# Reordered transfers in a decoder-layer kernel: w_out in page slots, output tiles between feed-forward tiles, eight page slots, a descriptor ring half as large

**Profiler page.** One profiled execution on the slowest core, in us unless ns is written; L12 is line 12 of the kernel. 1 busy time (PEld: TensorE's weight loads), 2 busy tenths in 40 slices (PEclk: granted clock), 3 DMA queues, 4 the chain that ended last, 5 costly groups with the idle time before them and its releaser, 6 DMA issues.

```text
span 2115.2 us, 32068 instructions; the slowest of 8 cores (2057.1 to 2115.2 us)
## 1 busy us (share of the span) xinstructions
PE 1606.0 (76%) x11334; PEld 790.9 (37%) x11334; DVE 772.1 (37%) x1880; ACT 663.1 (31%) x1140; POOL 330.1 (16%) x423
## 2 busy tenths in 40 slices
PE   0687865656577888877888877775569979999996
PEld 0343532334233344323433333332224434455542
DVE  0233311211114433253332332227864216822277
ACT  0435743434333445433433321112231211211111
POOL 2001222222221222212222222210001200000000
PEclk9978977877875777657998889887989999999998
DMA  9558697979795678756997889964458972343112
GB/s 156 161 129 139 120 168 130 171 119 177 124 159 115 131 137 161 119 97 122 153 171 140 153 138 175 162 124 153 139 153 156 198 141 61 113 92 66 30 60 100
DMA packets 95915, 281.01 MB, mean 133 GB/s; under 512 B 12400, under 2 KB 26128, under 8 KB 95760
## 3 DMA queue, kind: packets, MB, share of 16 engines
q0 software_dynamic: 56448, 205.04, 58.0%
q1 hardware_dynamic: 39312, 73.93, 11.1%
HBM read 445.32 MB, written 36.52 MB: 228 GB/s over the span
## 4 chain that ended last, share of the span: by engine, by line
PE 54%; DMA 18%; DVE 12%; issue 6%; ACT 4%; another core or an unknown queue 3%; SPq 2%; DVEq 1%; POOL 0%; ACTq 0%; POOLq 0%
PE ps L599 36%; DMA rp<-cpool,idx 8%; PE ps L759 6%; PE ps L779 5%; DMA r<-b_ada 3%; PE ps L704 3%; DMA wr<-wall 3%; PE ps L693 2%; DMA r<-xpT 2%; ACT r L986 2%; DVE bnst L1156 1%; SPq L1749 1%; DMA badaT<-b_adaT 1%; DVE r L1174 1%
## 5 line engine op out<-in xcount | busy, mean ns | idle before, releaser
L599 PE MATMUL ps<-r,wr 128*128 128x512 bf16 (+1 forms) x3360 | 749.8, 375 | 116.8 <-DVE r L1491 26.5
L599 PEld LDWEIGHTS ps<-r,wr 128*128 128x128 bf16 x3360 | 289.9, 102 | 467.3 <-issue 241.5
L1574 POOL DMA_INDIRECT rp<-cpool,idx x256 | 246.5, 963 | 851.8 <-PE ps L705 775.2
L986 ACT ACTIVATE r<-ps,biasD 128x512 bf16<-128x512 f32 (+1 forms) x320 | 195.0, 623 | 346.1 <-PE ps L759 279.0
L986 ACT ACTIVATE r<-ps,biasF 128x512 bf16<-128x512 f32 (+3 forms) x320 | 181.5, 624 | 260.4 <-PE ps L759 189.0
L759 PE MATMUL ps<-r 64*128 64x512 bf16 (+3 forms) x640 | 218.4, 415 | 56.3 <-ACT r L986 44.0
L779 PE MATMUL ps<-r 128*128 128x65 bf16 (+1 forms) x2176 | 213.2, 233 | 58.0 <-DVE r L1296 22.2
L779 PEld LDWEIGHTS ps<-r 128*128 128x128 bf16 x2176 | 154.5, 111 | 184.5 <-issue 146.3
L1599 POOL DMA_DIRECT2D wr<-wall x122 | 67.9, 564 | 756.9 <-PE ps L599 563.6
L599 PE MATMUL ps<-wr,r 128*128 128x256 bf16 (+1 forms) x800 | 157.6, 348 | 10.1 <-DMA wr<-wall 5.0
L1409 DVE TENSOR_TENSOR r<-ps,r 128x512 bf16<-128x512 f32 x88 | 60.5, 691 | 252.4 <-PE ps L599 241.6
(11 more groups left out here) (196 smaller groups left out, 1154.1 us busy)
## 6 DMA issues: line engine op xcount, KB each, us to landing
wr<-wall POOLq DMA_DIRECT2D x122, 512.0 KB
r<-xpT SPq DMA_DIRECT2D x32, 256.0 KB, 4.6
r<-xp SPq DMA_DIRECT2D x16, 512.0 KB, 4.3
zkeep<-r SPq DMA_DIRECT2D x16, 512.0 KB, 3.6
r<-zkeep SPq DMA_DIRECT2D x16, 512.0 KB, 3.9
yp<-r SPq DMA_DIRECT2D x16, 512.0 KB, 2.7
rp<-wall POOLq DMA_DIRECT2D x11, 512.0 KB, 28.3
kfp<-r SPq DMA_DIRECT2D x16, 256.0 KB
```

What stands on the lines that cost most here:

```text
L599: ins = pe.matmul(out, lhsT=l, rhs=r, start=(first and i == 0), stop=(last and i == len(pairs) - 1))
L986: act.activation(out=PT[s % NPT][:, j0 * 128:512], in_=ps("e", s)[:, 0:(4 - j0) * 128], func=AF.Exp, bias=b, scale=1.0).then_inc(*by_act.u ...
L1574: return pool.indirect_dma_start(out=out, out_offset=None, in_=table, in_offset=bass.IndirectOffsetOnAxis(ap=index, axis=0))
```

**Timings so far.**

| | before |
|---|---|
| median of 3 runs | 2137.51 us (2133.12 to 2139.52) |
| profiled execution | 2116.74 us; span 2115.2 us (core 3; the cores from 2057.1) |
| PE busy | 1606.0 us, 76% of the span |
| DVE / ACT / POOL busy | 772.1 / 663.1 / 330.1 us |
| chain that ended last | PE 54%, DMA 18%, DVE 12%, issue 6%, ACT 4% |
| software queue (pages, weights) | 205.04 MB, 58.0% of 16 engines |
| hardware queue (the rest) | 73.93 MB, 11.1% |

**Task.**

```python
shift1, scale1, gate1, shift2, scale2, gate2 = split(c @ w_ada + b_ada)      # c: one row per sequence
h  = x * (1 + scale1) + shift1
p  = h @ w_in          # FoX q,k,v, forget logits, Diff q,k,v, gates gA, gB
oA = forgetting attention, 8 heads x 64 (causal, bias c_t - c_s, c = cumsum(log sigmoid(f)))
oB = differential attention, 4 heads (q/k halves 64, v 128), headwise RMSNorm
m  = sigmoid(gA) * (oA @ w_branch_a) + sigmoid(gB) * (oB @ w_branch_b)
x  = LN(ALPHA * x + gate1 * (m @ w_out))
x  = LN(ALPHA * x + gate2 * SwiGLU(x * (1 + scale2) + shift2))
# x_prompt (8, 2048, 1024), x_sample (128, 8, 1024), D_FF 2816, page_size 128
# the sample part attends to 16 cached pages of each sequence, found by page_table, and to its 8 new tokens
# outputs: both x, and the new keys, values and forget values of both parts
```

**Change tried.**

- At the start, `badaT` and the first chunk of `xpT` are loaded right behind the conditions, ahead of the page table and the broadcasts; `xpT` gets eight buffers for four; VectorE and ScalarE make `modT` before the lambda of the Diff heads.
- The rows' bias has four buffers for two, loaded three ahead for one; eight of the sixteen "ada" rows move into the Diff attention.
- w_out is loaded once, into page slots 0 to 3, behind the last page. Before it passed twice through the weight slots.
- The five rows that output tiles need are loaded after the last page unit for at the first output step.
- "out" 10 to 17 stand behind "gu" 0 to 7 of the first half; the sample's tail moves from "gu" 1 to 8 to "gu" 8 to 15, and the down weights are queued from "gu" 15 for "gu" 10 on.

```diff
-NW, NP = 5, 7
+NW, NP = 5, 8
...
-    second = project("KB", 0, range(4)) + ada[4:8] + project("VB", 0, range(4)) + ada[8:12] + project("QB", 0, range(4)) + ada[12:]
+    second = project("KB", 0, range(4)) + ada[4:6] + project("VB", 0, range(4)) + ada[6:8] + project("QB", 0, range(4))
     plan += attention(0, 1, range(4), second)
-    plan += attention(1, 0, range(4), project("KB", 1, range(4)) + project("VB", 1, range(4)) + project("QB", 1, (0, 1)))
+    plan += attention(1, 0, range(4), ada[8:10] + project("KB", 1, range(4)) + ada[10:13] + project("VB", 1, range(4)) + ada[13:] + project("QB", 1, (0, 1)))
...
-    plan += [("out", t) for t in range(18)]
+    plan += [("out", t) for t in range(10)]
     for hf in range(2):
-        plan += [("gu", hf, f) for f in range(FC)]
+        for f in range(FC):
+            plan += [("gu", hf, f)] + ([("out", 10 + f)] if hf == 0 and f < 8 else [])
...
-    t0, t1 = at[plan.index(FIRST_UNIT)] + 8, at[plan.index(LAST_UNIT)]
+    t0, t1 = at[plan.index(FIRST_UNIT)] + 8, at[plan.index(LAST_UNIT)] - 22
...
-        if x[0] == "gu" and x[1] == 0 and x[2] >= 1 and x[2] <= 8:
-            out.append(("tail", x[2] - 1))
+        if x[0] == "gu" and x[1] == 0 and x[2] >= 8 and x[2] <= 15:
+            out.append(("tail", x[2] - 8))
...
-    if kind == "out" and x[1] < 16:
-        return [("WO", n) for n in range(4)]
...
-    nc = bass.Bass("TRN2", target_bir_lowering=False, dynamic_dma_scratch_size=8192)
+    nc = bass.Bass("TRN2", target_bir_lowering=False, dynamic_dma_scratch_size=4096)
...
-        ORDER.append((F0[10], 3, ("WD", x)))
+        ORDER.append((F0[15] + 1 + 3 * x, 3, ("WD", x)))
+    for n in range(4):
+        ORDER.append((uv[62] + 1, 3, ("WO", n)))
...
-        xin = [r4f[:, i * 512:(i + 1) * 512] for i in range(4)]
+        xin = [r4f[:, i * 512:(i + 1) * 512] for i in range(8)]
...
             def rows(b):
                 dve.wait_ge(filled, "rows", b)
-                dve.wait_ge(ba_got[b % 2], b)
-                if b >= 10:
-                    dve.wait_ge(mod_out[b % 2], b - 2)
-                dve.tensor_tensor(out=mrow[b % 2], in0=ps("rows", b)[0:NR, 0:256], in1=badab[b % 2], op=ALU.add).then_inc(*by_dve.up("rows", b))
+                dve.wait_ge(ba_got[b % 4], b)
+                dve.tensor_tensor(out=badab[b % 4], in0=ps("rows", b)[0:NR, 0:256], in1=badab[b % 4], op=ALU.add).then_inc(*by_dve.up("rows", b))
...
+            def load_out(n):
+                pool.wait_ge(filled, "page", max(p for p in range(256) if pslot(p) == WO_SLOT[n]))
+                pool.dma_start(out=page[WO_SLOT[n]], in_=block("WO", n)).then_inc(*wo_got[n].up("all", by=16))
...
+                if b == 15:
+                    sp.wait_ge(filled, "page", 255)
+                    sp.wait_ge(filled, "v", len(STEPS) - 1)
+                    for i in range(20, 24):
+                        sp.wait_ge(mod_out[i % 4], i)
+                    for dst, src in ((g1b, mod[0:1, G1:G1 + D]), (Gb, ln1g), (Bb, ln1b), (sc2b, mod[0:1, SC2:SC2 + D]), (sh2b, mod[0:1, SH2:SH2 + D])):
+                        sp.dma_start(out=dst, in_=every_row(src)).then_inc(*bc_got.up("all", by=16))
...
+            sp.dma_start(out=badaT[:, :], in_=b_adaT).then_inc(*bt_got.up("all", by=16))
+            load_xT(0)
+            sp.dma_start(out=xsn, in_=xsT.rearrange("(k p) t -> p k t", p=128)).then_inc(*xs_got.up("xsT", by=16))
...
-                    for b in (8, 9) if x[1] == 8 else (x[1] + 1,) if x[1] < 23 else ():
+                    for b in range(8, 12) if x[1] == 8 else (x[1] + 3,) if x[1] < 21 else ():
```

More of the change, by code:

```diff
@@ L272, in blocks @@
         return [("ABs", x[1] - 2)]
-    if kind == "tail" and x[1] == 6:
-        return [("WOs", n) for n in range(4)]
     return []
@@ L491, in build_program @@
         MB = r1d[:, 2432:2560]
-        mrow = [r1d[0:NR, 3072 + i * 256:3328 + i * 256] for i in range(2)]
-        badab = [r1d[0:NR, 3584 + i * 256:3840 + i * 256] for i in range(2)]
+        badab = [r1d[0:NR, 3072 + i * 256:3328 + i * 256] for i in range(4)]
         mfox = r1d[:, 0:512]; mdiff = r1d[:, 512:1024]; meye = r1d[:, 1024:1152].rearrange("p (q i) -> p q i", i=16)
@@ L510, in build_program @@
         xt = [r3f[:, i * 1024:(i + 1) * 1024] for i in range(4)]
-        g1b, Gb, Bb, sc2b = (r3f[:, 4096 + i * 1024:5120 + i * 1024] for i in range(4))
+        sc2b, sh2b = (r4f[:, i * 1024:(i + 1) * 1024] for i in range(2))
         h2bs = r3[:, 2 * 7168:2 * 7168 + 1024]; ltmps = [r3f[:, 6144 + i * 512:6656 + i * 512] for i in range(2)]; htmps = r3f[:, 5120:6144]
@@ L516, in build_program @@
         zt = [r3f[:, 5120 + i * 1024:6144 + i * 1024] for i in range(3)]
-        xin = [r4f[:, i * 512:(i + 1) * 512] for i in range(4)]
+        xin = [r4f[:, i * 512:(i + 1) * 512] for i in range(8)]
         stage = [r5f[:, i * 512:(i + 1) * 512] for i in range(4)]
-        xsn = r4f[:, 2048:3072].rearrange("p (k t) -> p k t", t=128); xst = r4f[:, 3072:4096].rearrange("p (k t) -> p k t", t=128)
         PT = [r4[:, i * 512:(i + 1) * 512] for i in range(NPT)]
@@ L531, in build_program @@
         page = [rp[:, i * 2048:(i + 1) * 2048] for i in range(NP)]
+        xsn = rp[:, 0:2048].bitcast(F32).rearrange("p (k t) -> p k t", t=128); xst = rp[:, 2048:4096].bitcast(F32).rearrange("p (k t) -> p k t", t=128)
         o = NP * 2048
@@ L538, in build_program @@
         oAs = rp[:, o:o + 1024]; sqs = rp[:, o + 1024:o + 2048].bitcast(F32)
+        g1b, Gb, Bb = (page[i].bitcast(F32) for i in range(4, 7))
+        WO_SLOT = (0, 1, 2, 3)
+        wo = [page[i].rearrange("p (k n) -> p k n", n=512) for i in WO_SLOT]
         wd = rp[:, 0:FC * 1024].rearrange("p (f d) -> p f d", d=1024)
@@ L550, in build_program @@
         page_got = [Count(nc, f"page_in_slot{i}") for i in range(NP)]
-        wd_got = Count(nc, "down_weights_landed")
-        consts = Count(nc, "constants_landed"); conds = Count(nc, "conditions_landed"); ptabs = Count(nc, "page_table_landed")
+        wd_got = Count(nc, "down_weights_landed"); wo_got = [Count(nc, f"out_weights_landed{i}") for i in range(4)]
+        consts = Count(nc, "constants_landed"); bt_got = Count(nc, "bada_columns_landed"); conds = Count(nc, "conditions_landed"); ptabs = Count(nc, "page_table_landed")
         wfa_got = Count(nc, "wfa_landed"); lg_got = Count(nc, "past_logf_landed")
-        x_got = [Count(nc, f"xT_in_slot{i}") for i in range(4)]; xs_got = Count(nc, "xsT_landed")
+        x_got = [Count(nc, f"xT_in_slot{i}") for i in range(8)]; xs_got = Count(nc, "xsT_landed")
         st_out = [Count(nc, f"stage_stored{i}") for i in range(4)]; lf_out = Count(nc, "logf_stored")
-        ba_got = [Count(nc, f"bada_in_slot{i}") for i in range(2)]; mod_out = [Count(nc, f"mod_stored{i}") for i in range(2)]
+        ba_got = [Count(nc, f"bada_in_slot{i}") for i in range(4)]; mod_out = [Count(nc, f"mod_stored{i}") for i in range(4)]
         o_got = Count(nc, "sample_o_moved"); g_out = [Count(nc, f"gate_stored{i}") for i in range(4)]; g_back = Count(nc, "gates_back")
@@ L561, in build_program @@
         y_out = [Count(nc, f"y_stored{i}") for i in range(3)]; ys_out = Count(nc, "ys_stored"); xs2_got = Count(nc, "xs_landed")
-        every = [filled, by_act, by_dve, by_pool, *w_got, *page_got, wd_got, consts, conds, ptabs, wfa_got, lg_got, *x_got, xs_got, *st_out,
+        every = [filled, by_act, by_dve, by_pool, *w_got, *page_got, wd_got, *wo_got, consts, bt_got, conds, ptabs, wfa_got, lg_got, *x_got, xs_got, *st_out,
                  lf_out, *ba_got, *mod_out, o_got, *g_out, g_back, *xt_got, *z_out, bc_got, bc2_got, bcs_got, bcf_got, *zt_got, *y_out,
@@ L592, in w256 @@
                 return weights(*x)[:, :].rearrange("p (k n) -> p k n", n=256)
-            def w512(*x):
-                return weights(*x)[:, :].rearrange("p (k n) -> p k n", n=512)
             def accumulate(out, pairs, first=True, last=True):
@@ L743, in tail @@
                     for h in range(2):
-                        ws = [w512("WOs", 2 * h + i) for i in range(2)]
+                        ws = [wo[2 * h + i] for i in range(2)]
                         p_ = fill(by_dve, "out", S, h)
@@ L835, in outproj @@
                     for h in range(2):
-                        ws = [w512("WO", 2 * h + i) for i in range(2)]
+                        ws = [wo[2 * h + i] for i in range(2)]
+                        for i in range(2):
+                            pe.wait_ge(wo_got[2 * h + i], "all")
                         if h == 0:
@@ L898, in h_by_features @@
                     i = c * 8 + k
-                    act.wait_ge(x_got[i % 4], c, k)
-                    act.activation(out=hT[:, k, c * 512:(c + 1) * 512], in_=xin[i % 4], func=AF.Identity, bias=modT[:, SH1 + k, 0:1],
+                    act.wait_ge(x_got[i % 8], c, k)
+                    act.activation(out=hT[:, k, c * 512:(c + 1) * 512], in_=xin[i % 8], func=AF.Identity, bias=modT[:, SH1 + k, 0:1],
```

(59 more changed lines are left out.)

**After the run.** Run time went down by 6.0%.

The changed kernel takes 2033.18 us (median of 4 runs, 1995.73 to 2064.48) against 2135.32 us (4 runs, 2122.74 to 2139.52) for the kernel before. The ratio is 0.9398 with a 95% interval of 0.9286 to 0.9509: 6% faster, 128 us of 2135.

A forecast was written before the change was run, and what follows sets the result against it. TensorE was taken to set the end almost everywhere, held up in four places; savings of 20 + 18 + 15 + 19, 72 us, from 2137.5 gave 2066 us, range 2030 to 2105.

The forecast's parts named there:

- a term that I had set to zero: Page gathers: the eighth page slot lets them run one further ahead, priced at nothing.
- The bias of the rows: Attention: loading b_ada three ahead takes most of VectorE's 54.8 us of waits away; a third counted, 18 us.
- The start: Kernel start: badaT and inputs first in the queue save some 13 us there, about 7 us later: 20 us.
- The output rows: Ahead of the first output tile: early load takes away VectorE's 18.4 us wait for rows of mod; 15 us counted.
- The output steps between gate-and-up tiles: Output stage: 8/18 of TensorE's 65.5 us LayerNorm waits, 29 us, less about 10 for later down weights: 19 us.
- The descriptor ring: Page stage: half-size ring holds back GpSimd's issues, 0.3 us on 389 transfers, 117 us, near 2183 us; slower given 0.04.

The follow-up runs named there:

- second run: The changed kernel run again with nothing edited, on the chip of two kernels with seven slots: 2046.32 us (1995.44 to 2140.65).

**Why the forecast was right in direction and too small.**

**The main cause was a term that I had set to zero.** The page buffers went from seven to eight, and I priced the eighth at nothing because I took it for one more page of depth on top of seven. A page unit uses four pages. With seven buffers the fourth page of a unit can be requested only when the first page of the unit just ahead has been used, with eight when the fourth page of the unit two back has. The traces show a lead of 8.9 us for the fourth page with seven buffers, and 21.0 us with eight; the other three had 21 to 24 us all along. With the eighth buffer undone alone the changed kernel took 2077.8 us for 2033.2; in the traces its last gate came 63.5 us later, 44 of them in the Diff attention, and its end 65 us later. TensorE's waits for pages rose from 55 to 111 us, and its busy time from 1547 to 1576 us (medians of the eight cores). So of some 112 us that the traces show between the two kernels, about 65 hang on the buffer. What the profile before offered for this was a wait of 57.5 us for pages, in sixteen pieces of up to 12.1 us, on its slowest core (60 to 1400 us), and I had not counted it:

```profile
PE ps L693 <- DMA rp<-cpool,idx: 57.5, 16, 12.1
```

**About half of it needs the new order.** In the kernel before, the buffer alone brought the fourth page's lead from 9.1 to 20.8 us and the last gate 30 us forward in the profile. In the timed runs it gave 25 us on cores 4 to 7 (2051 for 2076 us) and nothing on cores 0 to 3, so that the slowest core took 2131.1 us beside 2120.6. In the new order with all conditioning rows in the FoX attention it gave 41 us up to the last gate. Why the same lead is worth more there was not taken apart. Moving half of the conditioning rows out of the FoX attention was worth 22 to 29 us up to the last gate with eight buffers and 6 us with seven: with seven the FoX attention got 38 us shorter and the Diff attention, where half of the rows then stood, 30 us longer. With eight buffers the Diff attention took the rows for 15 us.

**The bias of the rows (18 us forecast).** I said that loading it three ahead takes most of the 54.8 us of VectorE's waits away, of which a third would show. The direction held and the reason did not: loaded one ahead again the kernel lost only 11 us, none of it in FoX attention, though VectorE then waited 90.9 us. With the rows' old place put back alone, FoX attention ended 44 us later, which is what it had gained: that came from rows that no longer stood there. A wait of VectorE of that size need not be one of TensorE. And the four buffers made a wait of their own: SyncE may reload a buffer only when its row has been stored, two such stores of 17 KB landed 21.04 and 19.95 us after their issue, and ScalarE stood 24.4 us behind the stage store after them. The Trainium skill, page "DMA: Bandwidth & Descriptors", section "Why a DMA increments its semaphore by 16 and not by 1", says that a transfer is split over the largest number of engines, 16 at most, that divides the slowest dimension of both its sides; by that rule seventeen rows go over one engine. The trace agrees: a load of b_ada of the same size is issued 0.3 us ahead of each of these stores, and from 362.5 to 378.8 us the queue's packets are the 17 rows of the load and then the 17 of the store, 1 KB each, no two at a time. So each 20 us holds two transfers, while the store of 256 KB right behind them landed after 12.92 us. No run here tried another number of rows.

**The start (20 us forecast, 10 read from the traces).** With `badaT` and the inputs first in the queue I counted 13 us at the start and 7 on later waits for inputs. The scale and shift were ready 14 us earlier, at 43.50 us. But the first projection is the sample's, and its inputs were loaded behind the prompt's first eight tiles and held it until 62.56 us; the first exponential of the attention came 10 us earlier. This part was not undone alone. I had looked at the wait that ended last, and not at the next one, which took its place.

**The output rows (15 us forecast, 10 measured).** These are the five rows that output tiles need, loaded earlier. The 18.4 us wait for them went away, and a wait of 9.0 us for the first x tile, which had been hidden under it, came out; with the loads put back to the first output step the way from the last gate to gate-and-up took 109.1 us for 98.7.

**The output steps between gate-and-up tiles (29 less 10, 19 us forecast).** TensorE's waits for the LayerNorm fell from 65.5 to 37.0 us, the 28.5 us of the estimate. Net the interleaving gave 14 us: with the steps in one block again the first half of gate-and-up ended 14 us later. The down weights, for which I took off 10 us, cost perhaps 4: from the last activation of the half to the first of the next it takes 93.1 us for 88.5. What took the other half of the 28.5 us is open. The whole stage from last gate to the end of the half gained 47 us (302.0 for 349.0), 14 by the interleaving and 10 by the early rows. The rest, some 22 us, was not taken apart. It may come from w_out being off the weight slots and from the later tail: with the output steps in a block in both, gate-and-up's first half took 164.1 us for 186.1, and in the kernel before 15.9 us of waits for weights stood there.

**The descriptor ring (the way to slower).** I had feared 0.3 us more for each transfer of GpSimd's queue, 117 us in all. It cost nothing that can be seen, though no run undid it alone. A gather holds GpSimd 954 ns for 963 before, and its gaps between gathers in the page stage are 44.3 us in total for 44.8.

Term by term, then: 20, 18, 15, 19 and 0 us stood in the sum, and 10 us was read at the start, and 11, 10, 14 and 65 us were measured for the parts undone singly, with 22 to 29 for the rows' place that I had in no term of its own. These overlap and exceed the 112 us. The timed runs point the same way with smaller sizes: on cores 4 to 7 the median of a run is 1974 us in the changed kernel (nine runs), and 6 us more with the bias loaded one ahead, 7 with the output rows late, 8.5 with the output steps in a block, 19 with the rows' old place and 54 with seven buffers.

**What to carry to other kernels.**

Count a ring of buffers in units of what one step consumes: with four pages to a step, seven slots give three pages a lead of two steps and the fourth a lead of one, and the worst page sets the wait. Undo parts singly and in pairs before giving each its price; work moved out of a crowded stage pays little if the stage that receives it has no room. When a wait that ends last is removed, look up which stands right under it.

**What the runs showed of the hardware that I had not expected.**

The kernel with eight slots was also granted the higher clock. Core 0 from 600 to 1200 us, changed kernel (second run), seven slots, seven slots with all rows in FoX (busy of PE, PEld, DVE, ACT, POOL; clock; DMA share; GB/s):

```profile
600.00:1200.00 600.00, 486.12 (x3936) 233.48 (x3937) 233.19 (x757) 242.39 (x416) 158.31 (x176) 0.87 0.94 161
```

```profile
600.00:1200.00 600.00, 485.14 (x3725) 228.06 (x3726) 222.71 (x732) 235.38 (x398) 150.22 (x165) 0.81 0.86 151
```

```profile
600.00:1200.00 600.00, 498.09 (x3591) 227.04 (x3591) 218.89 (x741) 240.51 (x408) 138.09 (x151) 0.76 0.78 139
```

TensorE is as busy in all three, but gets through 3936, 3725 and 3591 matmuls, at a clock of 0.87, 0.81 and 0.76 of full speed; these are means over stretches at its two levels, 2.4 and 1.2 GHz, of which 158, 223 and 287 us are at the lower one. Over the whole kernel the same 11334 matmuls took 1563.6 us of busy time on the slowest core with eight slots, and 1595.7 us with seven. So a part of what the eighth slot gave seems to have come as clock and not as waits, and why the clock differs is not settled here.

The second surprise is that a store of 17 KB in the page stage landed 20 us after its issue, with 34 rows of 1 KB passing one at a time, while one of 512 KB in the output stage has a median of 2.9 us from issue to landing.
